# Score blocks of a gated recurrence as 32x32 products on four column groups in place of 64x64 on two

### What is the reference?

```python
def chunked_recurrence(q, k, v, logf, s0):
    """S_t = diag(f_t) S_{t-1} + k_t v_t^T, o_t = S_t^T q_t, chunkwise over CHUNK positions."""
    ...
    def step(state, inp):
        qc, kc, vc, gc = inp
        b = jnp.cumsum(gc, axis=2)
        rel = jnp.where(causal[:, :, None], b[:, :, :, None, :] - b[:, :, None, :, :], -jnp.inf)
        scores = jnp.einsum('bhtd,bhsd,bhtsd->bhts', qc, kc, jnp.exp(rel))
        o = (jnp.einsum('bhts,bhsv->bhtv', scores, vc)
             + jnp.einsum('bhtd,bhdv->bhtv', qc * jnp.exp(b), state))
        ...
ox_f, _ = chunked_recurrence(qx, kxf, ix, gxf, sc_f)
ox_b, _ = chunked_recurrence(flip(qx), flip(kxb), flip(ix), flip(gxb), sc_b)
ox = ox_f + flip(ox_b)
```

### Which lines change?

Where a level's blocks lie within 32 tokens, and on the diagonal, a chunk becomes four products of 32x32 on the diagonal blocks, on four column groups (PSUM partitions from 0, 32, 64 and 96). Level 5, whose pairs lie in neighbouring blocks of 32, becomes four products of 32x32 with the other block of 32 as the queries. Level 6 stays as two products of 64x64. `half_ap` takes the plane of the queries from bit `level` of the offset. The products written without need (the half of a 64x64 block that no mask takes) are no longer computed.

```diff
--- before.py
+++ after.py
@@ -547,10 +547,10 @@
     return bass.AP(tile, base + lo, [[2 * T, P]] + dims)
 
 
-def half_ap(t, c, lo):
-
-    plane = 1 if lo else 0
-    return bass.AP(t, plane * T + c * P + lo, [[2 * T, P], [1, P // 2]])
+def half_ap(t, level, c, lo, n):
+
+    plane = lo >> level & 1
+    return bass.AP(t, plane * T + c * P + lo, [[2 * T, P], [1, n]])
 
 
 def total_ap(t, level, width, plane0, entry0, entry1):
@@ -581,7 +581,7 @@
     BLOCKS = [Q_OFF, FF_OFF, FB_OFF, I_OFF, OG_OFF]
     HALVES = 2 * len(BLOCKS)
     RING = 5
-    HALF = P // 2
+    NARROW, WIDE = P // 4, P // 2
 
     LAST_USE = ["q1", "c", "c", "vc", "g1"]
     FILL = [name for name in TASKS if name not in ("c", "vc")]
@@ -782,9 +782,9 @@
                 pe.wait_ge(v_p.sem, v_p.after(h, "ksum"))
                 pe.wait_ge(act_v.sem, act_v.after(h, "v"))
                 for c in range(NC):
-                    for lo in (0, HALF):
-                        last = pe.matmul(ps_x[lo:lo + HALF, c, lo:lo + HALF], k_tok[:, c, lo:lo + HALF],
-                                         q_next[:, c * P + lo:c * P + lo + HALF], start=True, stop=True)
+                    for lo in range(0, P, NARROW):
+                        last = pe.matmul(ps_x[lo:lo + NARROW, c, lo:lo + NARROW], k_tok[:, c, lo:lo + NARROW],
+                                         q_next[:, c * P + lo:c * P + lo + NARROW], start=True, stop=True)
                 last.then_inc(pe_r.sem, 1)
 
             def recur_start_state(h):
@@ -801,13 +801,15 @@
                 else:
                     pe.wait_ge(act_r.sem, act_r.after(h, f"pairs{l}"))
                     pe.wait_ge(v_r.sem, v_r.after(h, f"p{l - 1}"))
+                n = NARROW if 1 << l <= NARROW else WIDE
                 for c in range(NC):
-                    for lo in (0, HALF):
-                        if 2 << l <= HALF:
-                            to, queries = lo, pair_ap(q2, l, 0, c * P + lo, HALF)
+                    for lo in range(0, P, n):
+                        if 2 << l <= n:
+                            to, queries = lo, pair_ap(q2, l, 0, c * P + lo, n)
                         else:
-                            to, queries = HALF - lo, half_ap(q2, c, HALF - lo)
-                        last = pe.matmul(ps_x[lo:lo + HALF, c, to:to + HALF], stage[:, c * P + lo:c * P + lo + HALF],
+                            to = lo ^ n
+                            queries = half_ap(q2, l, c, to, n)
+                        last = pe.matmul(ps_x[lo:lo + n, c, to:to + n], stage[:, c * P + lo:c * P + lo + n],
                                          queries, start=True, stop=True)
                 last.then_inc(pe_r.sem, 1)
 
```

### Where does the old version spend its time?

One profiled execution on the slowest core, in us unless ns is written; L12 is line 12 of the kernel. 1 busy time (PEld: TensorE's weight loads), 2 busy tenths in 40 slices (PEclk: granted clock), 3 DMA queues, 4 the chain that ended last, 5 costly groups with the idle time before them and its releaser, 6 DMA issues. The chain is left out here.

```text
span 2069.4 us, 27995 instructions
## 1 busy us (share of the span) xinstructions
PE 1814.1 (88%) x10451; PEld 1488.6 (72%) x10451; DVE 1291.7 (62%) x1397; ACT 759.2 (37%) x924; POOL 652.2 (32%) x386
## 2 busy tenths in 40 slices
PE   6689979999999999999995996981899999999992
PEld 1468857787887878787874884860788888787872
DVE  1490004564747474564735885377699999999983
ACT  2300011232313223232322002542577777767762
POOL 0334334242515334242523330005024333342423
PEclk9799989999999999999998998985899999999996
DMA  7213131010101011010107764324699999999985
GB/s 266 87 61 101 71 101 41 21 41 25 46 15 46 20 41 46 25 41 25 51 26 247 251 227 144 115 96 174 267 366 390 379 391 376 390 374 396 376 319 193
DMA packets 172924, 344.97 MB, mean 167 GB/s; under 512 B 9063, under 2 KB 99916, under 8 KB 172750
## 3 DMA queue, kind: packets, MB, share of 16 engines
q1 hardware_dynamic: 161214, 304.51, 40.3%
q0 software_dynamic: 4608, 16.78, 3.2%
q10 hardware_dynamic: 7056, 23.07, 3.0%
HBM read 308.68 MB, written 35.65 MB: 166 GB/s over the span
## 5 line engine op out<-in xcount | busy, mean ns | idle before, releaser
L84 PE MATMUL h_ps_z<-ux_head,h_w_head 128*128 128x512 f32 (+1 forms) x912 | 345.3, 379 | 28.4 <-POOL h_w_tail L707 28.3
L86 PE MATMUL h_ps_z<-ux_head,h_w_tail 128*128 128x512 f32 (+1 forms) x912 | 336.6, 369 | 0.0
L85 PE MATMUL h_ps_z<-ux_tail,h_w_head 128*128 128x512 f32 (+1 forms) x912 | 336.4, 369 | 0.0
L2025 DVE TENSOR_TENSOR e_w_tail<-e_w_raw,e_w_head 128x2048 fp32r<-128x2048 f32 x122 | 272.5, 2285 | 9.0 <-ACT e_w_head L1938 9.0
L1938 ACT ACTIVATE e_w_head<-e_w_raw 128x2048 fp32r<-128x2048 f32 x128 | 236.3, 1904 | 16.6 <-DMA e_w_raw<-in_w_e_gate 8.5
L84 PEld LDWEIGHTS h_ps_z<-ux_head,h_w_head 128*128 128x128 f32 x912 | 172.8, 190 | 60.5 <-issue 18.1
L705 POOL TENSOR_TENSOR h_w_head<-h_w_raw,h_zeros 128x512 fp32r<-128x512 f32 x90 | 109.8, 1220 | 331.8 <-PE h_ps_z L86 328.2
L1847 POOL TENSOR_TENSOR e_settled<-e_zero_u 128x1 uint32<-128x1 uint32 x16 | 124.1, 7755 | 234.0 <-DVE e_rows L2064 234.0
L86 PEld LDWEIGHTS h_ps_z<-ux_head,h_w_tail 128*128 128x128 f32 x912 | 172.7, 189 | 29.2
L85 PEld LDWEIGHTS h_ps_z<-ux_tail,h_w_head 128*128 128x128 f32 x912 | 173.0, 190 | 26.3
L707 POOL TENSOR_TENSOR h_w_tail<-h_w_raw,h_w_head 128x512 fp32r<-128x512 f32 x90 | 161.4, 1793 | 7.1
(11 more groups left out here) (274 smaller groups left out, 3760.5 us busy)
## 6 DMA issues: line engine op xcount, KB each, us to landing
e_w_raw<-in_w_e_gate SPq DMA_DIRECT2D x64, 1024.0 KB, 9.7
e_w_raw<-in_w_e_up SPq DMA_DIRECT2D x64, 1024.0 KB, 7.2
e_w_raw<-in_w_e_down SPq DMA_DIRECT2D x64, 1024.0 KB, 6.7
h_w_raw<-in_w_in SPq DMA_DIRECT2D x90, 256.0 KB, 2.9
m_w_mod<-in_w_mod SPq DMA_DIRECT2D x16, 1024.0 KB, 5.6
wmod<-in_w_mod SPq DMA_DIRECT2D x4, 2048.0 KB, 17.1
m_gate<-scr_gates SPq DMA_DIRECT2D x16, 512.0 KB, 4.2
b_w_raw<-in_w_in SPq DMA_DIRECT2D x15, 512.0 KB, 3.9
```

The costliest lines, as they stand in the source:

```text
L84: pe.matmul(out, w[0], x[0], start=start, stop=False)
L85: pe.matmul(out, w[0], x[1], start=False, stop=False)
L86: return pe.matmul(out, w[1], x[0], start=False, stop=stop)
L2025: v.tensor_tensor(w_tail[:, n % SPLIT], w_raw[:, n % RAW], w_head[:, n % SPLIT].bitcast(F32), ALU.subtract).then_inc(v_gu.sem, 1)
```

### What were the times without the change?

| | |
|---|---|
| time, median of 3 | 2067.25 us (2066.84 to 2067.73) |
| profiled execution | 2071.25 us, span 2069.4 us |
| TensorE busy | 1814.1 us (88%), 10451 matmuls |
| VectorE busy | 1291.7 us (62%) |
| ScalarE busy | 759.2 us (37%) |
| GpSimd busy | 652.2 us (32%) |

### Did it help?

Run time stayed within half a per cent, up by 0.23%.

| | before | after |
|---|---|---|
| median of 20 runs each | 2068.15 us (2066.4 to 2072.0) | 2073.94 us (2068.34 to 2079.28) |
| profiled execution, span | 2069.4 us | 2073.9 us |
| TensorE matmuls recorded | 10451 | 12243 |
| instruction blocks fetched (queue q8) | 29, 0.48 MB | 93, 1.52 MB |

The ratio is 1.0023, 95% interval 1.0015 to 1.0030: slower by some 6 us. The traced execution after the change took 2075.77 us, 1.8 us above the median. The products themselves became much faster. This is TensorE's timeline after the change (start us, length us, line, shapes, records; in brackets the idle time before it and what ended it): first the start of the first head, which has no branch back in front of it, then the start of the second and the third.

What follows compares the result with a forecast made beforehand. TensorE was taken to bound the stage of the eight heads; 56 stages at +0.03 us each (1.02 against 0.96 us, less 0.03 us of latency) add 2 us, giving 2070 us, range 2048 to 2110 us.

Steps and rivals of the forecast that it cites:

- slower as the likeliest of three: Whole kernel: slower by over 0.2% had chance 0.44, within 0.2% 0.32, faster by over 0.2% 0.24.
- the likeliest case: The 56 changed stages: nearly even, two column groups at a time in both forms, +2 us in all, 2070 us.
- TensorE sets the pace of the heads' stage: Stage of the eight heads: TensorE busy 689 of 726 us, so a product stage's cost goes nearly whole into the time.
- At most two column groups at a time: Changed stages: only neighbouring products' records overlap, 28 ns plus 4 ns handover a product, 1.02 us against 0.96 us.
- 112 ns of a 128-column record: Product stages: measured record cost, scaled to some 56 ns for 64 columns and some 28 ns after the change.
- Starts in twos: Profile rows before: starts in twos less than 20 ns apart, 60 ns from the next two; used against a hard spacing.
- Full overlap of four groups: Changed stages, faster side: 14 ns a product, 0.45 us a stage, -25 us, 2042 us; faster by over 0.2% had 0.24.
- an issue cost of 25 to 30 ns a record: Changed stages, slower side: 64 records take 1.6 to 1.9 us, adding 36 to 50 us; slower by over 0.2% had 0.44.
- twice the products in each stage: Each of 56 changed stages: 32 products, 64 records of some 28 ns, instead of 16 products, 32 records.

### Why was the prediction right in its time and wrong in its mechanism?

The forecast was 2070 us, nearly no change, with slower as the likeliest of three; measured were 2073.94 us against 2068.15 us, 5.8 us more. The main cause is that TensorE's loop over the heads grew from 1444 to 1892 instructions: at each of its six branches back TensorE then stood still for instructions, some 25 us in all, more than the 20 us that the narrow products save. That forecast and time lie so near is an accident: two large effects of opposite sign, neither of which was in the likeliest case, nearly cancel.

- **TensorE sets the pace of the heads' stage, so that what a product stage costs goes into the time.** Right. With TensorE's loop written out on both sides, so that nothing else changes, the narrow products save 20.0 us (2069.07 to 2049.02 us). The 56 stages at 1.15 - 0.76 = 0.39 us each make 22 us.
- **At most two column groups at a time, 32 ns a product, +0.03 us a stage.** This step failed. A stage of 32 products takes 0.76 us and not about 1.2 us, and a product starts every 18 ns. An estimate from the 112 ns of a 128-column record gives 28 ns for a record of 32 columns, so a product of two records keeps its group busy for 56 ns, and some three groups are at work at once. The error was in the reading: on two groups a product every 60 ns is what both a two-at-a-time rule and free overlap give, as each group is then occupied all the time. Starts in twos did not tell them apart, and the narrower rule was taken for the likeliest. The Trainium skill, page "TensorE: Matmul & The Clock Gate", section "Part 3: Packing small matmuls — row/col tiling", has matmuls at different tile positions of the array, column positions among them, run side by side with about 4 ns of issue each; the trace agrees that they run side by side, at 9 ns a record.
- **Full overlap of four groups, as the faster side, would save 25 us.** By its own terms the prediction's sum is off: it took the 0.45 us that a stage would last for what it would save. 0.96 - 0.45 + 0.03 = 0.54 us a stage would be 30 us. Measured were 0.39 us a stage and 20.0 us.
- **As the slower side, an issue cost of 25 to 30 ns a record.** It doesn't exist here: 9 ns. The same page of the Trainium skill states, in the section "Wait — 56ns, not 53.3ns?", that start-to-start never drops below about 25 ns; over column groups the measured 9 ns decides. The kernel did get slower, and that side had the largest chance, but not for this reason.
- **What the change adds: twice the products in each stage.** This step failed too, and it decides the outcome. The prediction priced the added products by their time on the array alone and put the cost of their code at nothing, without a reason. The body of TensorE's loop grew from 1444 to 1892 instructions. Before, no block of instructions was fetched between 445 and 1000 us, inside the loop; after, 56 blocks of 16 KB. Each of the six branches back leaves TensorE idle for about 4.3 us in two holes, 25.6 us in all, and the granted clock drops from 1.00 to 0.50 for some microseconds (four transposes take 1.12 us instead of 0.65 us). With the loop written out the holes vanish and the time falls from 2073.94 to 2049.02 us, 4.2 us for each branch back. Between the two traced executions the seven heads get 32.4 us shorter, 5.4 us for each.
- **That it is the size of the body, and not the narrow products,** was shown the other way round as well: the kernel before, with 441 increments of an unused semaphore in the loop (1885 instructions) and no narrow product, has the same hole at the same six places, 31 us in all, beside the 41 us that the increments cost themselves. With 1572 instructions (only the diagonal and level 0 narrow) every second branch back stalls in the one traced execution, which is the slowest of ten (2081.28 us); the median is that before, 2071.22 us, ratio 1.0004 (0.9988 to 1.0020).
- **How the fetching works.** After the change 1.52 MB came in 93 packets on the instruction queue, 16 KB each. Straight code that fetches 45 blocks between 445 and 1000 us has no hole, and the loops of 1885 and 1892 instructions have one at each turn. The Trainium skill, page "Runtime: NRT & Kernel Launch", section "Instruction fetch mechanics", tells the mechanism: instructions are prefetched in sequence in blocks of 16 KiB, and a taken branch to code outside what is held waits for a fetch. The trace agrees on both. That section of the Trainium skill gives TensorE room for 2048 instructions, and speaks of a window of two blocks, which is 512, in its warning on branches. The runs fit neither as a bound for a loop: one of 1444 instructions turned without a fetch, one of 1572 stalled at some turns, and one of 1892 at each; the measurement decides. That blocks prefetched behind the branch take up part of the room would fit, but wasn't tried.

The balance by medians: 20.0 us saved by products that overlap better (2069.07 to 2049.02 us), 24.9 us lost at six stalled branches (2049.02 to 2073.94 us), and 0.9 us between the loop of the kernel before and its written-out form (2068.15 and 2069.07 us), which is within the scatter; together the 5.8 us measured.

### What carries over to other kernels?

Count the instructions of a loop body before and after a change that splits operations: here a loop of TensorE with 1444 instructions ran without a fetch and one of 1892 lost some 4 to 5 us at each turn, which turned a gain of 20 us into a loss of 6. In a profile the sign is an "issue" wait right after a loop's branch together with packets on the instruction queue inside the loop; writing the loop out took it away here. Small float32 products on separate column groups do overlap: four groups of 32x32 took 0.76 us where two groups of 64x64 took 1.15 us for the needed blocks.

### What did the runs show of the hardware that was not expected?

- Matmuls of 32 columns on four column groups start every 9 ns on average, weight loads included (64 records in 0.76 us).
- A loop of 1444 instructions on TensorE turned without a stall, and ones of 1885 and 1892 stalled at each turn. One of 1572 stalled at every second turn in the one execution that was traced, and its ten runs spread from 2062.21 to 2081.28 us, which suggests that the number of stalls changes from one execution to the next.
- After such a branch nine matmuls still ran before the longer hole, with narrow and with wide products alike (x9 in three kernels).
- At this place two idle stretches of 1.3 and 3.0 us, with nine matmuls between them, were followed by a fall of the granted clock to 0.50. Over the seven heads TensorE was busy 619.4 us instead of the 599.0 us of the written-out form for the same records, so that a hole of 4.3 us cost 5.4 us in the traced executions.
